# A two-block transformer kernel: weight splits moved ahead of the last row, squares summed before six means, and last residual tiles in two banks

### What is the reference?

```python
def first_block(x, ...):
    h = rms_norm(x, norm1_g[l])                       # n1
    proj = h @ w_in[l]
    ...
    mixed = jax.nn.sigmoid(g_attn) * y_attn + jax.nn.sigmoid(g_ssd) * y_ssd
    x = x + mixed @ w_out[l]                          # tiles "out"
    x = x + peer_ffn(rms_norm(x, norm2_g[l]), ...)    # n2; experts chosen by top-k

def rms_norm_2(x, w):
    y = x * lax.rsqrt(jnp.mean(x * x, axis=-1, keepdims=True) + EPS)
    return y * w

def second_block(x, c, ctx, ...):
    for layer in range(2):
        shift_m, scale_m, gate_m, shift_f, scale_f, gate_f = jnp.split(silu_c @ ada_w[layer] + ada_b[layer], 6, axis=-1)
        h = modulate(rms_norm_2(x, norm_mix_w[layer]), shift_m, scale_m)      # l0 (with nc for ctx), od
        y = even_mixer(...) if layer == 0 else short_conv_mixer(...)          # end in tiles "eo", "oo"
        x = x + gate_m[:, None, :] * y
        h = modulate(rms_norm_2(x, norm_ffn_w[layer]), shift_f, scale_f)      # f0, f1
        x = x + gate_f[:, None, :] * conv_ffn(h, ...)                         # tiles "up", "down"
    return rms_norm_2(x, final_norm_w)                                        # fin

def conv_ffn(h, w_up, conv_w, conv_b, w_down):
    a, val = jnp.split(h @ w_up, 2, axis=-1)
    return (jax.nn.gelu(dwconv3(a, conv_w, conv_b), approximate=False) * val) @ w_down
```

### What does the change do?

At the norms n1, n2, f0, od, f1 and fin VectorE adds the squares of slices 0 to 5 into one slice, and TensorE's mean takes three slices (the sum, 6 and 7) where it took eight. The last tile of `out`, `oo` and `down` is put into two banks (`last_two`), and its residual and squares go half by half, with the low halves of later units behind them. The root's table is loaded by an activation of its own ahead of the squares. `keep` adds matmuls whose result is not used. `first_tiles` (and the first tiles behind l0) wait for a high slice and then for a low one. In `ffn`, the units of the first down tile are split in front of the work on row 21; `last_tile` puts only the first half's last row off. Two loads of the second block come in two pieces at four marks. In the choice of experts one compare and one multiply become sixteen fused operations, and the exponent and list transposes stand one expert unit earlier. Splits near `ao` 1 move to `ao` 2.

The diff, cut:

```diff
+    def after(self, i, n):
+        s = sum(1 for u in self.split if u < i)
+        return self.split[min(s + n, len(self.split)) - 1] + 1
...
+        SUMMED = ["n1", "n2", "f0", "od", "f1", "fin"]
+        def summed(name):
+            return S["norm_sum"], SUMMED.index(name) + 1
...
+            def last_two(key, w, c, nk, x, need, between=iter(())):
+                for half in range(2):
+                    P = take((key, half))
+                    for k in range(0, nk, 8):
+                        n = min(8, nk - k)
+                        i, hi, lo = unit((key, half, k), w, c + half, k * 128, n * 128, 128)
+                        for q in range(n):
+                            need(k + q)
+                            last = product(P[:, 0:256], hi[:, q, :], lo[:, q, :], x[0][:, k + q, :], x[1][:, k + q, :],
+                                           k + q == 0, k + q == nk - 1)
...
+                    last.then_inc(B.full((key, half), len(W.units)), 1)
+                    W.done[i] = B.is_full((key, half))
...
+            def keep(P, n, start=True):
+                for _ in range(n):
+                    mm(P[:, 256:384], ident, ident, start=start, stop=True, skip_group_check=True)
+
-            def mean(name, J, sq, ids=range(8)):
+            def mean(name, J, sq, ids=range(8), idle=0):
                 P = take((name, "stat"), ids)
-                for k in range(8):
-                    t.wait_ge(*step_of(name, "sq", k))
+                for k in (0, 6, 7) if name in SUMMED else range(8):
+                    t.wait_ge(*(step_of(name, "sq", k) if k or name not in SUMMED else summed(name)))
                     for tt in range(2):
                         last = mm(P[:, tt:tt + 1], sq[:, k, tt * 128:tt * 128 + 128], J[:, 0:1], start=k == 0 and tt == 0,
                                   stop=k == 7, skip_group_check=True)
+                    if k == 0:
+                        keep(P, idle, False)
...
             def stat(name, J, sq, ids=range(8)):
-                mean(name, J, sq, ids)
-                row(name, ids)
+                mean(name, J, sq, ids, 2)
+                row(name, ids, 2)
...  (first_tiles)
+                keep(P, 4)
                 for k in range(8):
-                    need(k)
+                    need_h, need_x = need
+                    need_h(k)
                     for n, (o, i, hi, lo) in enumerate(u):
-                        last = product(o, hi[:, k, :], lo[:, k, :], x[0][:, k, :], x[1][:, k, :], k == 0 and n != 1, k == 7, skip=True)
+                        mm(o, hi[:, k, :], x[0][:, k, :], start=k == 0 and n != 1, stop=False, skip_group_check=True)
+                        mm(o, lo[:, k, :], x[0][:, k, :], start=False, stop=False, skip_group_check=True)
+                    need_x(k)
+                    for n, (o, i, hi, lo) in enumerate(u):
+                        last = mm(o, hi[:, k, :], x[1][:, k, :], start=False, stop=k == 7, skip_group_check=True)
...  (last_tile)
-                        for q in range(n if k + n < nk else n - 1):
+                        late = half == 0 and k + n == nk
+                        for q in range(n - 1 if late else n):
...
+                        if half and k == 0:
+                            j, o0, hi, lo = kept
+                            need(nk - 1)
+                            product(o0, hi, lo, x[0][:, nk - 1, :], x[1][:, nk - 1, :], False, True, skip=True).then_inc(W.used(j), 1)
...  (ScalarE)
             def residual(name, i, key, x, sq):
+                if i == 3 and (key, 0) in B.units:
+                    end = B.units[key, 1]
+                    for half, n in enumerate((1 if (key, 1, 8) in W.at else 2, 3)):
+                        halves(W.after(end, n))
+                        a.wait_ge(*B.is_empty((key, half)))
+                        square(name, 6 + half, x, sq)
...
+            def root_table():
+                a.wait_ge(S["consts"], 1)
+                put(small[:, 57:58], eps, ACT.Sqrt)
...  (ScalarE, ffn)
                 for i in range(22):
+                    if i == 21:
+                        halves(W.at[down, 0, 8] + 1)
...
+                halves(W.at[down, 0, 16] + 1)
                 gated(21)
+                root_table()
...  (VectorE)
+            def half_bank(key, a):
+                lows(W.after(B.units[key, 1], 2) if a else B.units[key, 1])
+                v.wait_ge(*B.is_full((key, a)))
+                return B[key, a]
+            def sums(name, sq, i):
+                if i == 2:
+                    v.wait_ge(*step_of(name, "sq", 3))
+                    tt_(sq[:, 0:2], sq[:, 0:2], sq[:, 2:4], ALU.add).then_inc(own.up(), 1)
+                if i == 3:
+                    v.wait_ge(*step_of(name, "sq", 5))
+                    v.wait_ge(own.sem, own.n)
+                    tt_(sq[:, 0:2], sq[:, 0:2], sq[:, 4:6], ALU.add).then_inc(own.up(), 1)
+                    v.wait_ge(own.sem, own.n)
+                    tt_(sq[:, 0], sq[:, 0], sq[:, 1], ALU.add).then_inc(S["norm_sum"], 1)
...
-                        tt_(eq, p[:, tt * 128:tt * 128 + 128].unsqueeze(2).to_broadcast([128, 128, 16]),
-                            iota[:, 0:16].unsqueeze(1).to_broadcast([128, 128, 16]), ALU.is_equal).then_inc(own.up(), 1)
-                        tt_(e4, e4, if16[:, tt, s].unsqueeze(2).to_broadcast([128, 8, 16, 16]), ALU.mult).then_inc(own.up(), 1)
+                        for j in range(16):
+                            last = stt(e4[:, :, :, j], p3, float(j), if16[:, tt, s, :, j:j + 1].to_broadcast([128, 8, 16]),
+                                       ALU.is_equal, ALU.mult)
+                        last.then_inc(own.up(), 1)
...  (VectorE, ffn)
+                    if i == 21:
+                        lows(W.at[("down", l, 0), 0, 8] + 1)
...
+                lows(W.at[("down", l, 0), 0, 16] + 1)
                 gated(21)
...  (SyncE)
-                if i == at["layer"]:
+                if i == at["layer0"]:
-                    e.dma_start(xc, D["ctx"].rearrange(wide, b=256)).then_inc(S["ld_xc"], 16)
+                    e.dma_start(xc[:, 0:4], D["ctx"].rearrange(wide, b=256)[:, 0:4]).then_inc(S["ld_xc"], 16)
...
+                if i == at["layer2"]:
                     s.wait_ge(S["spill"], 16)
-                    e.dma_start(x2, spill).then_inc(S["ld_x2"], 16)
+                    e.dma_start(x2[:, 0:4], spill[:, 0:4]).then_inc(S["ld_x2"], 16)
```

More of the change, by code:

```diff
@@ L342, in build @@
         NORMS = ["n1", "n2", "nc", "l0", "f0", "od", "f1", "fin"]
-        RES = {"n2": 0, "l0": 4, "f0": 8, "od": 12, "f1": 16, "fin": 20}
+        RES = {"n2": 0, "l0": 3, "f0": 7, "od": 11, "f1": 14, "fin": 17}
         root2, rstd, root8, rstd8 = small[:, 36:38], small[:, 38:40], small[:, 4:12], small[:, 12:20]
@@ L394, in tile @@
                 W.done[i] = B.is_full(key)
+            def last_two(key, w, c, nk, x, need, between=iter(())):
[8 more added lines that the diff above has]
+                                           k + q == 0, k + q == nk - 1)
+                        if k + n < nk:
+                            last.then_inc(W.used(i), 1)
+                        if half == 0 or (nk > 16 and k == 0):
+                            next(between, None)
+                    last.then_inc(B.full((key, half), len(W.units)), 1)
+                    W.done[i] = B.is_full((key, half))
             def quarters(key, w, c, xs=None):
@@ L450, in mean, with row @@
                                   stop=k == 7, skip_group_check=True)
+                    if k == 0:
+                        keep(P, idle, False)
                 last.then_inc(B.full((name, "stat"), len(W.units)), 1)
-            def row(name, ids=range(8)):
+            def row(name, ids=range(8), idle=0):
                 P = take((name, "row"), ids)
+                keep(P, idle)
                 t.wait_ge(S["rstd"], NORMS.index(name) + 1)
@@ L485, in last_tile @@
             def last_tile(key, w, c, nk, x, need, between):
-                P, kept = take(key), []
+                P, kept = take(key), None
                 for half in range(2):
@@ L492, in last_tile @@
                         i, hi, lo = unit((key, half, k), w, c + half, k * 128, n * 128, 128)
-                        for q in range(n if k + n < nk else n - 1):
+                        late = half == 0 and k + n == nk
+                        for q in range(n - 1 if late else n):
                             need(k + q)
                             last = product(o, hi[:, q, :], lo[:, q, :], x[0][:, k + q, :], x[1][:, k + q, :],
-                                           half == 0 and k + q == 0, False, skip=True)
-                        if k + n < nk:
+                                           half == 0 and k + q == 0, half == 1 and k + q == nk - 1, skip=True)
+                        if late:
+                            kept = i, o, hi[:, n - 1, :], lo[:, n - 1, :]
+                        elif k + n < nk:
                             last.then_inc(W.used(i), 1)
```

(103 more changed lines are left out.)

8 lines of the change are left out of this document (4 added, 4 removed).

### What did one profiled run look like?

The page is one execution under the profiler, slowest core; times in us unless marked ns, Lnnn a source line. Parts: engine busy times, 40 slices in busy tenths (PEclk is TensorE's granted clock), DMA queues, the critical chain, the costliest instruction groups (busy, mean ns, idle before and its releaser), DMA issues.

```text
span 2184.1 us, 40308 instructions
## 1 busy us (share of the span) xinstructions
PE 2117.2 (97%) x16826; PEld 2042.7 (94%) x16826; DVE 1538.8 (70%) x2684; ACT 1121.8 (51%) x1740; POOL 274.9 (13%) x256
## 2 busy tenths in 40 slices
PE   8999999999999999999999999999998999999998
PEld 7898899999998999999999999998878999999998
DVE  6787689775995777886777586573456886766764
ACT  5566677545444666654443454562245553445553
POOL 0000000002899445410000000000000000000000
PEclk9999999999999999999999999999899999999999
DMA  5433433667554444457767676322015677554553
GB/s 196 162 132 127 134 123 116 212 197 243 188 184 165 141 142 144 139 181 235 241 230 260 222 248 235 112 91 89 29 35 173 243 246 247 196 193 150 185 173 116
DMA packets 104005, 375.43 MB, mean 172 GB/s; under 512 B 11536, under 2 KB 12176, under 8 KB 103184
## 3 DMA queue, kind: packets, MB, share of 16 engines
q1 hardware_dynamic: 103824, 372.86, 50.8%
HBM read 370.71 MB, written 2.10 MB: 171 GB/s over the span
## 4 chain that ended last, share of the span: by engine, by line
PE 81%; DVE 8%; ACT 5%; DMA 2%; POOL 2%; issue 1%; SPq 0%; DVEq 0%; ACTq 0%
PE ps L365 23%; PE ps L366 22%; PE ps L367 22%; DVE wl L1458 3%; PE ps L724 3%; POOL wl L2153 2%; ACT wh L1027 1%; PE ps L449 1%; DVE arena L1582 1%; PE ps L521 1%; PE ps L433 1%; PE ps L434 1%; PE ps L435 1%; PE ps L818 1%; PE ps L837 1%
## 5 line engine op out<-in xcount | busy, mean ns | idle before, releaser
L365 PE MATMUL ps<-xah,wh 128*128 128x256 f32 x2944 | 844.5, 287 | 16.3 <-DVE xal L1483 5.4
L366 PE MATMUL ps<-xal,wh 128*128 128x256 f32 x2944 | 832.5, 283 | 0.0
L367 PE MATMUL ps<-xah,wl 128*128 128x256 f32 x2944 | 831.8, 283 | 0.0
L1458 DVE TENSOR_TENSOR wl<-raw,wh 128x1024 fp32r<-128x1024 f32 (+2 forms) x548 | 644.7, 1197 | 208.8 <-ACT wh L1027 207.4
L1027 ACT ACTIVATE wh<-raw 128x1024 fp32r<-128x1024 f32 (+1 forms) x608 | 620.6, 1036 | 322.7 <-PE ps L367 198.4
L365 PEld LDWEIGHTS ps<-xah,wh 128*128 128x128 f32 x2944 | 560.7, 190 | 29.0 <-issue 18.4
L366 PEld LDWEIGHTS ps<-xal,wh 128*128 128x128 f32 x2944 | 561.0, 191 | 0.5 <-issue 0.2
L367 PEld LDWEIGHTS ps<-xah,wl 128*128 128x128 f32 x2944 | 560.5, 190 | 0.0
L365 PE MATMUL ps<-hh,wh 128*128 128x256 f32 x1024 | 292.1, 285 | 10.3 <-DVE wl L1458 8.6
L366 PE MATMUL ps<-arenar,wh 128*128 128x256 f32 x1024 | 289.8, 283 | 0.0
L367 PE MATMUL ps<-hh,wl 128*128 128x256 f32 x1024 | 289.7, 283 | 0.0
(11 more groups left out here) (330 smaller groups left out, 2927.7 us busy)
## 6 DMA issues: line engine op xcount, KB each, us to landing
raw<-in_pu SPq DMA_DIRECT2D x128, 512.0 KB, 3.3
raw<-in_pv SPq DMA_DIRECT2D x128, 512.0 KB, 3.6
raw<-in_ada SPq DMA_DIRECT2D x96, 512.0 KB, 4.3
raw<-in_ff_up SPq DMA_DIRECT2D x88, 512.0 KB, 3.6
raw<-in_w_xbc SPq DMA_DIRECT2D x32, 512.0 KB, 3.3
raw<-in_ff_down SPq DMA_DIRECT2D x32, 512.0 KB, 4.0
raw<-in_w_z SPq DMA_DIRECT2D x16, 512.0 KB, 3.3
raw<-in_w_so SPq DMA_DIRECT2D x16, 512.0 KB, 3.9
```

The costliest lines, as they stand in the source:

```text
L365: mm(o, w0, x0, start=start, stop=False, skip_group_check=skip)
L366: mm(o, w0, x1, start=False, stop=False, skip_group_check=skip)
L367: return mm(o, w1, x0, start=False, stop=stop, skip_group_check=skip)
L1458: tt_(W.lo(i), W.raw(i), W.hi(i).bitcast(f32), ALU.subtract).then_inc(S["lowV"], 1)
```

### How long did it take before?

| what | value |
|---|---|
| median of 3 runs | 2185.55 us |
| profiled execution, its own time | 2185.88 us |
| its span in the trace | 2184.1 us |
| TensorE matmul busy | 2117.2 us, 97% |
| VectorE busy | 1538.8 us, 70% |
| ScalarE busy | 1121.8 us, 51% |
| GpSimd busy | 274.9 us, 13% |
| mean granted TensorE clock | 0.979 |
| HBM read | 370.71 MB |

### What was predicted before the run?

TensorE was taken to bound the kernel nearly everywhere, so gains come only where it stands or runs at half clock. 13.5 + 1 + 4 + 4 + 2 = 24.5 us off 2185.55 gives 2161 us, 8 in 10 between 2149 and 2174.

### What happened to the run time?

Run time went down by 1.5%.

The changed kernel takes 2151.35 us, the median of 4 runs (2150.82 to 2153.82), beside 2185.45 us for the kernel before on the same chip. The ratio is 0.9848, with a 95% interval of 0.9836 to 0.986: about 34 us less. The profiled execution took 2151.5 us with a span of 2149.7 us, and the mean granted clock rose from 0.979 to 0.989.

What follows compares the result with a forecast made beforehand.

Steps and rivals of the forecast that it cites:

- The norms: At the norms between two chains of products, a shorter wait and a higher granted clock were to save 17.5 us.
- the chain: At five norms, 20 fewer mean passes (2.3 us) and a first product released 0.5 us sooner: 13.5 us in all.
- the clock: At four norms, a shorter wait with matmuls kept running holds more granted clock: 1 us each, so 4.
- f1: At this feed-forward norm of layer 1, about 3 us from the shorter wait and 1 us from the granted clock.
- f0: At this feed-forward norm of layer 0, 2 us from the shorter wait, residual tiles staying whole, and 1 us from granted clock.
- n1: At the first norm, the root's table load goes ahead of the squares; no gain was counted.
- l0: At the norm behind the experts and ahead of layer 0's feed-forward, a gain of about 1 us.
- The starts of the down tiles: Inside the down tiles, splitting weights ahead of the last row removes most of two TensorE waits, 2.20 and 2.21 us: 4 together.
- Loads, later splits and the choice: Loads in pieces and later low halves elsewhere were given 2 us; the fused expert choice, lying beside products, nothing.
- The way to the other side: Kept matmuls and earlier splits block the queues, norms lose their gain, list transposes wait: about 2191 us; slower given 0.02.

### Why was the prediction right in its outcome, and which terms it mis-sized?

The forecast was 2161 us with a range of 2149 to 2174; the kernel took 2151.35 us. The gain was 34 us where the terms added up to 24.5, so the outcome is inside the range, and the sum was 10 us short: some 12 us too little at the down tiles and the loads, 2.5 too much at l0.

**The main cause.** TensorE bounds the kernel, and the change takes away places in which it stood or ran at half clock: 17.7 us at five norms, 9.2 us in the stretches with the down tiles, 5.7 us in the experts behind the list, of 34.4 us between the two spans. At f1 the stretch from the last product before the norm to the first tile done fell from 18.65 to 12.69 us, and the granted clock over 14 us rose from 0.63 to 1.00. Undone one at a time in the changed kernel, the mean over three slices is worth 13 to 15 us, the earlier start of the down tiles about 14, the loads in pieces 7 to 8 and the kept matmuls about 7.

**The norms: right in the sum, 17.5 foreseen and 17.7 us found.** Two parts made it, as the prediction had them: a shorter chain and a higher clock. The shorter mean is on the path: with the mean over eight slices put back, the kernel took 2164.76 us, and od and f1 cost 2.6 and 3.3 us more. The kept matmuls hold the clock: without them the kernel took 2158.07 us, and the clock at od and f1 fell from 1.00 to 0.88 and 0.76. The split between the parts was less good: 13.5 us were foreseen for the chain and 4 for the clock, and about 7 of the 17.7 go when the kept matmuls go. The sum also hides that f1 gained 6.0 where 4 were foreseen and f0 1.7 where 3 were, so that it came out to 0.2 us is in part luck. At f0, whose last residual tile stays whole, the mean waits 1.23 us for VectorE's sum and 1.89 us for the last squares, and the clock over f0 is 0.82. With the old choice of experts put back the same waits stand in the trace, but the clock was 0.90 and f0 took 17.20 us in place of 18.71, while the stretch ahead of it took 1.6 us more; so 1.5 us of f0 come and go with the clock under the same code.

The waits are in the timeline of f0 after:

```profile
1642.36 0.58 PE L483 MATMUL ps<-J,sc 128*128 128x1 f32 x4 [1.23 <-DVE sc L1551]
...
1645.38 1.87 PE L483 MATMUL ps<-J,sc 128*128 128x1 f32 x8 [1.89 <-ACT sc L1086]
```

**n1: right, nothing foreseen and nearly nothing found.** The table's load stands ahead of the squares, and the first product starts at 19.50 us where it started at 18.15; but the first tiles are done at 28.53 us before and 28.56 us after.

**l0: wrong.** 1 us of gain was foreseen for l0, where the mean keeps its eight slices and the first tiles now wait for a high slice and then for a low one; the stretch took 16.20 us where it took 14.67, with a clock of 0.79 over it where it was 0.88. The gain shows in no run: with the start of the down tiles put back, which leaves l0 as it is, l0 took 14.65 us at a clock of 0.88, as before the change. Without the kept matmuls it took 15.79, so they are at most about 0.4 of the 1.5 us lost; the rest comes and goes with the clock under the same code, and why it fell further in most traces stays open.

**The starts of the down tiles: mis-sized, 4 us foreseen and 9.2 found.** The prediction counted two stops, 2.20 and 2.21 us, each ahead of the second down tile of a layer, and gave 4 us for removing most of them. It left out the largest one, 4.18 us behind the first weight unit of the first down tile in layer 0, and the half clock behind both stops there: of 346 matmuls 43 started more than 0.18 us after the one ahead, which cost 4.03 us over the step of 0.1185 us between the others; after the change it is 20 and 1.88 us. Stops of 6.38 us became 2.13, which with the clock (2.15 us) makes 6.4 of the 7.0 us in layer 0. With the start of the down tiles put back, the kernel took 2165.09 us, about 14 us more; that part alone, put in the kernel before, was worth 6.4 us with an interval of 3.7 to 9.0. The parts are not additive: the new order of the last tile leans on the splits being done early.

**Loads, later splits and the choice: mis-sized, 2 us foreseen and about 9 found** (5.7 in the experts behind the list, 1.5 ahead of it, about 2 in other stretches). The prediction never looked at what the whole loads stopped. The trace before had it, with 22 of the next 101 matmuls at half clock, 2.1 us more:

```profile
1180.98 0.58 PE L365 MATMUL ps<-hh,wh 128*128 128x256 f32 x1 [3.70 <-DVE wl L1458]
```

With the loads whole the stop of 3.70 us and a clock of 0.83 over 20 us are back; with pieces it is 0.93 us and 1.00. That run was 7 to 8 us slower, of which this place shows about 5. The fused choice was given nothing; with the old choice and the old place of the lists the stretch is 1.7 us longer by its trace, while its time, ratio 0.9866 with an interval of 0.9845 to 0.9887, is not apart from the whole change.

**The way to the other side: not met.** It was that kept matmuls, earlier splits and the earlier list stand in the queues ahead of what the path waits for, about 2191 us, a figure that was worked out from no row. Without the kept matmuls the norms cost more and not less, except for about 0.4 us at l0 and 0.1 at f0. The list did come to wait, 3.2 us, which the prediction named; but it replaced waits of 5.3 us for GpSimd.

What stays open is some 6 us of the run with eight slices and 2 to 3 us of the run with whole loads. Single undone parts cost 7, 14, 14, 7 and about 2 us, in sum more than the 34 us of the whole; the parts are not additive, and n2 alone differs by 2.2 us between two traces with the same code there.

### What carries over to other kernels?

Price a stop of TensorE as the stop plus the half clock behind it: in this kernel 3.70 us of standing cost about 2 us more in slow matmuls, and 6.4 us cost 4. List every stop in the chain of waits before adding up terms; the one left out here (4.18 us) was larger than the two that were counted. Where a serial chain cannot be made shorter, matmuls that write unread columns of the bank can fill it, if the path does not queue behind them. Before a difference of 1 to 2 us in a stretch is put down to an edit, compare traces that have the same code there: here they differ by as much.

### What did the runs show of the hardware?

Kept matmuls in a chain of 4 us, with TensorE standing 0.22 us ahead of the first product, left the granted clock at 1.00 (2.4 GHz) through od and f1; without them, with a stop of 1.21 us ahead of f1's first product, it fell to 0.76 over 14 us, with single products stepping at about 0.21 instead of 0.12 us. At f0, where TensorE stood 1.23 and 1.89 us in spite of kept matmuls, the clock was 0.82.

The fused choice was not faster on VectorE. Its operation takes 0.39 us in the median and up to 2.58 us while GpSimd makes low halves, as the group of that line after and GpSimd's own line after show (duration in ns, minimum, median and maximum):

```profile
L1870 DVE SCALAR_TENSOR_TENSOR arenap<-arenap x64: 364/390/2583, 631.9 to 688.4; 128x128 f32<-128x128 f32 x64
```

```profile
L2255 POOL TENSOR_TENSOR wl<-raw,wh x19: 2389/2440/2508, 640.5 to 697.6; 128x1024 fp32r<-128x1024 f32 x19
```

Sixteen of them took 14.57 and 14.65 us beside GpSimd, and 5.93 us where GpSimd made low halves in the first part only; the compare and the multiply that they replace took 4.38 and 4.36 us, 8.7 together. The loss was VectorE's and the win GpSimd's: its low half took up to 4.46 us before (2.40 in the median) and at most 2.51 after, and TensorE's waits for it went from 5.3 us to nothing; with the two operations put back it took up to 4.48 us, and waits of 5.3 us were there again. The Trainium skill, "SBUF — State Buffer", section "Who interferes with whom", says that a VectorE instruction with two SBUF inputs contends with a GpSimd instruction that reads SBUF, and that the port pair which they share is an exclusive lock. The traces agree: the longest fused operation, 2.58 us, is about as long as one GpSimd operation, 2.44 us.

The root's table load takes 1.28 us wherever it stands, and at the feed-forward it now runs beside products (1786.95 us, in the first down tile of layer 0). The Trainium skill, "ScalarE: Activation LUTs", section "What ACT_TABLE_LOAD costs", states about 1283 ns for the load itself; the trace agrees with 1.28 us.
